# Sharing sixteen gather rows as 6 for u and 10 for v in a two-layer backbone with expert retrieval

**Profiler page.** The page is one execution under the profiler, slowest core; times in us unless marked ns, Lnnn a source line. Parts: engine busy times, 40 slices in busy tenths (PEclk is TensorE's granted clock), DMA queues, the critical chain, the costliest instruction groups (busy, mean ns, idle before and its releaser), DMA issues.

```text
span 2599.7 us, 21455 instructions
## 1 busy us (share of the span) xinstructions
PE 1432.5 (55%) x6942; PEld 633.8 (24%) x6942; DVE 1535.0 (59%) x3968; ACT 335.8 (13%) x660; POOL 1488.4 (57%) x1546
## 2 busy tenths in 40 slices
PE   7896763466657554455344533469865434443343
PEld 3456420123314331122101101027553000100000
DVE  1327769769755655655675654417286776477452
ACT  2321201122201100010001000015111000000000
POOL 0003757777766675555677667610047777777773
PEclk9998886777878876677666766579877556556656
DMA  9716999999999999999999999941279999999996
GB/s 347 261 49 259 405 406 408 407 409 371 407 406 407 406 403 405 404 405 403 404 409 409 405 404 409 377 164 34 92 283 397 409 409 409 409 409 407 410 409 261
DMA packets 282573, 928.49 MB, mean 357 GB/s; under 512 B 27600, under 2 KB 28384, under 8 KB 282208
## 3 DMA queue, kind: packets, MB, share of 16 engines
q0 software_dynamic: 221184, 805.40, 78.4%
q1 hardware_dynamic: 61280, 121.73, 12.8%
HBM read 925.98 MB, written 1.05 MB: 357 GB/s over the span
## 4 chain that ended last, share of the span: by engine, by line
DMA 31%; PE 23%; POOL 23%; DVE 11%; issue 10%; ACT 2%; SPq 0%; POOLq 0%; DVEq 0%; ACTq 0%
DMA RING<-in_p_v,IDV 23%; POOL RING L609 23%; DMA RING<-in_p_u,IDX 7%; PE acc L1165 7%; DVE RING L693 4%; PE wk L1365 4%; PE wk L1227 4%; PE wk L1350 3%; PE wk L1151 1%; PE wk L1194 1%; PE wk L1309 1%; PE acc L1267 1%; DVE TI L682 1%; ACT HT L1021 1%; DMA RING<-in_ada_w 1%
## 5 line engine op out<-in xcount | busy, mean ns | idle before, releaser
L693 DVE SCALAR_TENSOR_TENSOR RING<-RING,acc 128x1024 f32<-128x1024 f32 x768 | 920.2, 1219 | 571.5 <-DMA RING<-in_p_u,IDX 527.5
L1165 PE MATMUL acc<-RING,ST 128*32 128x512 f32 x3072 | 629.2, 963 | 990.1 <-DMA RING<-in_p_v,IDV 987.3
L609 POOL DMA_INDIRECT RING<-in_p_u,IDX x768 | 738.6, 962 | 667.9 <-DVE WG L957 404.2
L609 POOL DMA_INDIRECT RING<-in_p_v,IDV x768 | 748.2, 974 | 425.6 <-PE acc L1165 219.1
L1165 PEld LDWEIGHTS acc<-RING,ST 128*32 128x32 f32 x3072 | 122.3, 149 | 1396.2 <-issue 1384.2
L1365 PE MATMUL wk<-HT,WR 128*128 128x256 f32 x768 | 183.6, 403 | 25.9 <-DMA WR<-in_p_w_q 23.9
L1365 PEld LDWEIGHTS wk<-HT,WR 128*128 128x128 f32 x768 | 155.7, 204 | 58.9 <-issue 32.9
L1227 PE MATMUL wk<-WR,HT 128*128 128x512 f32 x256 | 119.4, 624 | 6.1 <-DMA WR<-in_o_w_in 3.9
L1124 ACT ACTIVATE GA<-A 128x16 f32<-128x16 f32 x48 | 10.3, 215 | 705.2 <-DVE RING L693 705.0
L1397 PE MATMUL wk<-SELW,WE 128*128 128x512 f32 x96 | 75.8, 881 | 40.0 <-DVE WE L714 40.0
L1126 ACT ACTIVATE ST<-wk 128x512 f32<-128x512 f32 x48 | 28.7, 597 | 388.4 <-PE wk L1397 388.4
(11 more groups left out here) (177 smaller groups left out, 1528.6 us busy)
## 6 DMA issues: line engine op xcount, KB each, us to landing
WR<-in_ada_w SPq DMA_DIRECT2D x31, 1024.0 KB, 14.9
WR<-in_p_w_q SPq DMA_DIRECT2D x24, 1024.0 KB, 10.3
RING<-in_ada_w SPq DMA_DIRECT2D x17, 1024.0 KB, 13.6
WR<-in_o_w_in SPq DMA_DIRECT2D x14, 1024.0 KB, 11.6
RING<-in_p_u,IDX POOLq DMA_INDIRECT x768, 11.8
RING<-in_p_v,IDV POOLq DMA_INDIRECT x768, 11.8
WR<-in_e_w_in SPq DMA_DIRECT2D x8, 1024.0 KB, 13.7
WR<-in_e_w_out SPq DMA_DIRECT2D x7, 1024.0 KB, 12.6
```

The lines of the kernel that those rows point to most:

```text
L609: pool.indirect_dma_start(out=ring[:, n % NU, :], out_offset=None, in_=tables[table], in_offset=bass.IndirectOffsetOnAxis(ap=rows, axis=0) ...
L693: nc.vector.scalar_tensor_tensor(out=U[:, s % NU, :], in0=U[:, s % NU, :], scalar=1.0, in1=acc[:, 1, :], op0=ALU.mult, op1=ALU.mult, accum ...
L1165: ins = nc.tensor.matmul(acc[32 * g:32 * g + 32, 0, hf * 512:hf * 512 + 512], ST[:, c % 2, s, :], V[:, s % NV, hf * 512:hf * 512 + 512], s ...
```

**Starting point.**

| | before |
|---|---|
| median of three runs | 2602.95 us |
| profiled execution, its own time | 2601.51 us |
| span of its trace | 2599.7 us |
| TensorE matmul busy | 1432.5 us (55%) |
| VectorE busy | 1535.0 us (59%) |
| GpSimd busy | 1488.4 us (57%) |
| queue of the indirect transfers | 805.40 MB, 78.4% of 16 engines' span |
| moved over the span | 357 GB/s on the mean; 403 to 410 GB/s in the stretches of 20 us in which the DMA engines are full |
| chain that ended last | v transfers 23%, GpSimd issue line 23%, u transfers 7%, v matmuls 7% |

**Task.**

```python
def chunk(xc):                                   # xc (128, 1024)
    q = (xc @ w_q).reshape(128, 8, 256)
    s1, s2 = scores of the two halves of q against keys1, keys2      # (128, 8, 128) each
    v1, i1 = lax.top_k(s1, 16)
    v2, i2 = lax.top_k(s2, 16)
    cand = v1[..., :, None] + v2[..., None, :]
    sv, si = lax.top_k(cand.reshape(128, 8, 256), 16)
    idx = i1[si // 16] * 128 + i2[si % 16]       # gathers along the last axis
    g = jax.nn.softmax(sv, axis=-1)
    u = u_tab[idx]
    a = gelu(einsum('chkd,cd->chk', u, xc))
    return einsum('chk,chkd->cd', g * a, v_tab[idx])
```

**Patch.** The sixteen rows of RING stay. Rows 0 to 5 now hold u, rows 6 to 15 hold v, in both layers. Each row has a semaphore of its own, and the number that a dot or a matmul waits for is worked out by `ring_row` when the program is built. A u row waits for the dot of six rows before it (before: eight), a v row for the matmul of ten rows before it (before: eight). The count of rows now begins anew with each layer; the first rows of layer 1 wait for all dots and matmuls of layer 0.

```diff
-NU = NV = 8
+NROWS = 16
+URING = (tuple(range(6)), tuple(range(6)))
+VRING = (tuple(range(6, 16)), tuple(range(6, 16)))
...
+def gathers(l):
+
+    return TOPK * PH * len(ORDER[l])
+
+
+def ring_row(rings, l, n):
+
+    r = rings[l][n % len(rings[l])]
+    before = sum(len(range(k[m].index(r), gathers(m), len(k[m]))) for m in range(l) for k in (URING, VRING) if r in k[m])
+    return r, before + n // len(rings[l]) + 1
...
-        u_in = [sem(f"u_in{i}") for i in range(NU)]
-        v_in = [sem(f"v_in{i}") for i in range(NV)]
+        row_in = [sem(f"row_in{i}") for i in range(max(r for ring in URING + VRING for r in ring) + 1)]
...
-            def gather_u(c, s):
-                if c > 0 or s >= NU:
-                    pool.wait_ge(dotted, c * TOPK + s - NU + 1)
+            def gather_u(l, c, s):
+                n = (c - 32 * l) * TOPK + s
+                if n >= len(URING[l]):
+                    pool.wait_ge(dotted, c * TOPK + s - len(URING[l]) + 1)
+                elif l > 0:
+                    pool.wait_ge(dotted, 32 * l * TOPK)
+                    pool.wait_ge(vsum, 32 * l * TOPK)
...
-            def gather_v(c, s):
-                if c > 0 or s >= NV:
-                    pool.wait_ge(vsum, c * TOPK + s - NV + 1)
+            def gather_v(l, c, s):
+                n = (c - 32 * l) * TOPK + s
+                if n >= len(VRING[l]):
+                    pool.wait_ge(vsum, c * TOPK + s - len(VRING[l]) + 1)
...
-                    dve.wait_ge(u_in[s % NU], 16 * (2 * c + s // NU + 1))
+                    r, uses = ring_row(URING, l, (c - 32 * l) * TOPK + s)
+                    dve.wait_ge(row_in[r], 16 * uses)
...
+                rows = [ring_row(VRING, l, (c - 32 * l) * TOPK + s) for s in range(4 * q, 4 * q + 4)]
...
-                for s in range(4 * q, 4 * q + 4):
-                    pe.wait_ge(v_in[s % NV], 16 * (2 * c + s // NV + 1))
+                for r, uses in rows:
+                    pe.wait_ge(row_in[r], 16 * uses)
```

More of the change, by code:

```diff
@@ L375, in program @@
         WR = sb("WR", [P, WSLOTS, KC // 2, CW])
-        RING = sb("RING", [P, NU + NV, D])
-        U, V = RING[:, 0:NU, :], RING[:, NU:NU + NV, :]
+        RING = sb("RING", [P, NROWS, D])
         G1B, G2B = BC[:, 0, :], (BC[:, 3, :], BC[:, 4, :])
@@ L518, in slot_rows, with row @@
             return RING[:, r:r + 2, :].rearrange("p a b -> p (a b)").rearrange("p (k n) -> p k n", k=KC // 2)
+        def row(r):
+            return RING[:, r, :]
         def block_used(name):
@@ L606, in _, with gather @@
             tables = {"u": t["p_u"].rearrange("l n d -> (l n) d"), "v": t["p_v"].rearrange("l n d -> (l n) d")}
-            def gather(table, ring, n, rows, slot_in):
-                pool.indirect_dma_start(out=ring[:, n % NU, :], out_offset=None, in_=tables[table],
-                                        in_offset=bass.IndirectOffsetOnAxis(ap=rows, axis=0)).then_inc(slot_in[n % NU], 16)
-            def gather_u(c, s):
-                if c > 0 or s >= NU:
-                    pool.wait_ge(dotted, c * TOPK + s - NU + 1)
-                col = (c % PH) * TOPK + s
-                gather("u", U, s, IDX[:, (c // PH) % 2, col:col + 1], u_in)
-            def gather_v(c, s):
-                if c > 0 or s >= NV:
-                    pool.wait_ge(vsum, c * TOPK + s - NV + 1)
+            def gather(table, rings, l, n, rows):
+                r, _ = ring_row(rings, l, n)
+                pool.indirect_dma_start(out=row(r), out_offset=None, in_=tables[table],
+                                        in_offset=bass.IndirectOffsetOnAxis(ap=rows, axis=0)).then_inc(row_in[r], 16)
+            def gather_u(l, c, s):
[5 more added lines that the diff above has]
+                    pool.wait_ge(vsum, 32 * l * TOPK)
+                col = (c % PH) * TOPK + s
+                gather("u", URING, l, n, IDX[:, (c // PH) % 2, col:col + 1])
+            def gather_v(l, c, s):
+                n = (c - 32 * l) * TOPK + s
+                if n >= len(VRING[l]):
+                    pool.wait_ge(vsum, c * TOPK + s - len(VRING[l]) + 1)
                 col = (c % PH) * TOPK + s
-                gather("v", V, s, IDV[:, (c // PH) % 2, col:col + 1], v_in)
+                gather("v", VRING, l, n, IDV[:, (c // PH) % 2, col:col + 1])
             def turned(l, c):
@@ L636, in _ @@
                     for s_ in range(4 * q, 4 * q + 4):
-                        gather_u(c, s_)
+                        gather_u(l, c, s_)
                     if c > 32 * l:
                         for s_ in range(4 * q, 4 * q + 4):
-                            gather_v(c - 1, s_)
+                            gather_v(l, c - 1, s_)
                 elif s[0] == "experts_end":
@@ L645, in _ @@
                     for s_ in range(TOPK):
-                        gather_v(c, s_)
+                        gather_v(l, c, s_)
         @block.vector
@@ L687, in topk16, with dots @@
                         after()
-            def dots(c, q):
+            def dots(l, c, q):
                 for s in range(4 * q, 4 * q + 4):
-                    dve.wait_ge(u_in[s % NU], 16 * (2 * c + s // NU + 1))
-                    nc.vector.scalar_tensor_tensor(out=U[:, s % NU, :], in0=U[:, s % NU, :], scalar=1.0,
+                    r, uses = ring_row(URING, l, (c - 32 * l) * TOPK + s)
+                    dve.wait_ge(row_in[r], 16 * uses)
+                    nc.vector.scalar_tensor_tensor(out=row(r), in0=row(r), scalar=1.0,
                                                    in1=acc[:, 1, :], op0=ALU.mult, op1=ALU.mult,
@@ L970, in _ @@
                         ready(("xin", l, tile))
-                    dots(chunk0(l, tile) + h, q)
+                    dots(l, chunk0(l, tile) + h, q)
                     if tile != ORDER[l][0] and (h, q) == (0, 3):
@@ L1151, in tr, with vsums @@
                 return nc.tensor.transpose(out, in_, ident[0:k, 0:k])
-            def vsums(c, q):
+            def vsums(l, c, q):
                 n, h = c // PH, c % PH
+                rows = [ring_row(VRING, l, (c - 32 * l) * TOPK + s) for s in range(4 * q, 4 * q + 4)]
                 if q == 0:
@@ L1165, in vsums @@
                         ins = nc.tensor.matmul(acc[32 * g:32 * g + 32, 0, hf * 512:hf * 512 + 512], ST[:, c % 2, s, :],
-                                               V[:, s % NV, hf * 512:hf * 512 + 512],
+                                               row(rows[g][0])[:, hf * 512:hf * 512 + 512],
                                                start=((h, q) == (0, 0)), stop=((h, q) == (PH - 1, 3)))
@@ L1401, in _ @@
                     if c > 32 * l:
-                        vsums(c - 1, q)
+                        vsums(l, c - 1, q)
                 elif kind == "experts_end":
@@ L1405, in _ @@
                     for q in range(4):
-                        vsums(c, q)
+                        vsums(s[1], c, q)
 INPUTS = ["x", "c", "ctx", "c_ctx", "ada_w", "ada_b", "norm1_g", "norm2_g", "final_g", "e_w_in", "e_q_norm_g",
```

**Effect.** Change in run time: +0.98%.

The changed kernel takes 2626.76 us, the median of seven runs (2624.79 to 2631.27), against 2601.43 us for the kernel before on the same chips: a ratio of 1.0098, 95% interval [1.0087, 1.0109]. It is slower by 25 us. The time lies in the predicted range and on the side held likeliest, but the predicted loss was 5 us.

What follows compares the result with a forecast made beforehand. The prediction took the transfers to bound the kernel where the change acts. From 2603 us it took 5 us off for the layer ends and added 10 us for late dots, giving 2608 us, range 2594 to 2632.

Steps and rivals of the forecast that it cites:

- the side held likeliest: Whole kernel: slower by over 0.2%, chance 0.42, against 0.29 for faster by over 0.2% and 0.29 for within 0.2%.
- The transfers bound both expert stages: Both expert stages: DMA engines full at 400 to 410 GB/s in most 20 us stretches; the split can't speed these.
- most of the 219 us of waits for v's matmuls were worth little: GpSimd's waits before v rows: the queue stays full behind most, so most of that relief is worth nothing.
- a relief at the ends of the layers: Layer ends, only v rows left: two of the last four issued earlier, 2.5 us off, about 5 us both layers.
- a loss at late dots: Expert stages: with six u rows GpSimd must see two more dots before each u; 10 us of dry queue.
- four stretches that were already dry: Stretches including 1940, 580 to 620 and 240 to 260 us: two rows more of dry queue each, 2.6 us, 10 us total.
- the places where VectorE is only nearly full: Stretches where VectorE is nearly but not fully busy: no loss from the two u rows was counted there.

**Why the prediction had the side right and the size wrong.**

**The main cause, as measured.** Giving u six rows instead of eight and v ten, in an order in which each stage's u rows are issued ahead of its v rows, costs 25 us (2601.4 to 2626.8 us). It is the sum of a cost and a gain: six rows for u alone, with v left at eight, took 2641.2 us, 40 us more, and v's two further rows brought back 14.5 us. A group is four u rows. With eight rows, two groups, it needs only dots of the group before the last. With six, the third and fourth row need dots of the group just before, and where these are late GpSimd stops in the middle of a group, with v rows that have room standing behind. Its waits for dots go from 56.3 to 302.7 us, the longest from 6.0 to 15.7 us. The transfers, the bound of the expert stages, run dry: amid layer 0's stage 15 instead of 4 stretches of 20 us are under 380 GB/s.

**Shown by runs.** The new code with the old split took 2601.8 us: the semaphores cost nothing. Issuing the v rows first, with six and ten rows, took 2597.4 us: the six rows cost 25 us only in the order in which the v rows stand behind their wait. That order with eight and eight took 2611.7 us, so the order isn't a gain by itself. In one table (the kernel before took 2601.4, 2601.0 and 2599.5 us beside these runs):

| us | eight and eight | six and ten |
|---|---|---|
| u rows first | 2601.8 | 2626.8 |
| v rows first | 2611.7 | 2597.4 |

In these four, the faster split is the one that gives room to the kind issued first, whose wait holds the other kind back; that this is the reason is argued from the code and the waits. With the v rows first, GpSimd has up to four more v rows on their way when it stops for a dot, 5.1 us of transfers at 1.28 us each, and its longest stop for a dot is 6.0 us instead of 15.7. VectorE's idle time at the place of the longest stop also fell, from 12.8 to 4.1 us, so those rows aren't the whole of it.

**Where it is lost and gained.** A layer's expert stage falls into the part up to the start of its last dot, and the end, where only v rows are left. The times are from one trace of each kernel, in us; "last dot" is the start of it:

| u and v rows | 8 and 8 (before) | 6 and 8 | 6 and 10 | 6 and 10 in layer 1 alone |
|---|---|---|---|---|
| layer 0, first gather to last dot | 1463.5 | 1500.5 | 1499.8 | 1463.2 |
| from there to layer 1's first gather | 215.8 | 213.3 | 207.1 | 213.2 |
| layer 1, first gather to last dot | 657.8 | 660.3 | 660.5 | 662.9 |
| from there to the end | 44.2 | 44.2 | 37.7 | 38.5 |

Two traces of the old split, in the old and the new code, differ by up to 2.7 us in a row of this table. Six u rows cost 36 to 37 us up to layer 0's last dot. Ten v rows instead of eight change nothing there beyond that difference; they shorten the ends, by 6 to 9 us each.

**What was right.** The transfers bound both expert stages at about 400 to 410 GB/s, and most of the 219 us of waits for v's matmuls were worth little: 188 of them vanished, and the kernel grew slower. A wait of GpSimd costs only what is left of it after the transfers in flight have been served. At 867 us GpSimd stopped for 15.67 us and the DMA engines were short only from 880 us on, by about 4 us in all (shares of 0.44, 0.68 and 0.94 of 1.03 in three windows of 4 us). The two opposed terms, a relief at the ends of the layers and a loss at late dots, both exist, and the loss is the larger, as forecast.

**The step that failed: the price of the two u rows.** The prediction put this loss at four stretches that were already dry, 2.6 us each, 10 us, and at nothing for the places where VectorE is only nearly full. It measured 40 us (six rows for u, eight for v: 2641.2 us). The four themselves did about what was forecast: they fell from 366 to 270, 363 to 299, 332 to 307 and 320 to 282 GB/s, together 11 us at 409 GB/s. The rest lay where nothing was put: eleven more stretches of layer 0 fell under 380 GB/s. The 20 us stretches had hidden them because each was full or nearly so, most at a DMA share of 1.03. Full says that the queue didn't run dry; it doesn't say how close it was. At the place of the largest stop VectorE had been idle even longer in the kernel before, 14.2 us, and eight rows covered it.

**The other term: the relief at the ends.** It was put at 2.5 us a layer, two issues of GpSimd, 5 us in all. It measured 14.5 us, the difference between eight and ten v rows beside six for u. At layer 1's end GpSimd's stops of 6.08, 4.91 and 3.95 us became 1.75 and 5.55 us, 7.6 us less. With the new split in layer 1 alone the kernel changed by -1.0 to +3.6 us: that layer's end became 5.7 us shorter and the part before it 5.1 us longer, so the relief didn't show. Both terms were about a third or a quarter of what was measured and stood on opposite sides, and the range reached to 2632 us; that 2626.8 us lies in it owes something to luck.

**Late dots are not a matter of VectorE's busy share.** The prediction looked for late dots where VectorE is busy 19 of 20 us. At the largest stop VectorE was idle for 12.83 us: in its order the weights of a chunk stand ahead of the next dots, these need the gelu, the gelu stands on ScalarE behind evictions of scores, and the scores take 16 us on TensorE. A choice of 6.6 us followed. The 9.5 us stop at 587 us is of the same kind: VectorE was idle for 9.96 us, until TensorE had turned the next tile's tokens. In or just before each of the eight longest stops, 7.6 to 15.7 us, VectorE stood idle for 7.5 us or more, up to 16.0 us. All eight stand in layer 0, where such work of the later tiles and of layer 1 is filled in; the run with the new split in layer 1 alone bounds that layer's share of the loss at 3.6 us.

**Why v isn't simply the side that can spare rows either.** With eight rows for u and six for v the kernel took 2778.0 us, with six for u and eight for v 2641.2 us. V rows are freed four at a time and only once all four have landed, so six v rows stop GpSimd all along both stages (434.0 us of waits for matmuls, in 180 stops).

**What stays open.** How much of the 25 us belongs to the score blocks and how much to choices and turned tiles wasn't separated: no run took one of these away. No run gave v its ten rows at the ends of the layers alone, where nearly all of their gain was made. The sums of dry time are read from windows of 20 us and aren't a count of causes.

The Trainium skill, in "DMA: Bandwidth & Descriptors", section "Anatomy of one DMA — SWDGE (gpsimd) path", gives one such transfer a fixed part of about 2.0 us and the bytes at 436e9 per second; an estimate by that page for 0.52 MB is 3.2 us. The traces' shortest time from issue to landing was 4.2 us before and 5.2 us after, and the median 11.8 us before and 9.3 us after: most of the time here is taken to be the queue of other rows, which the page's single transfer doesn't have. The Trainium skill's "Perfetto Trace Analysis", section "DMA Instruction — SWDGE (GPSIMD)", says that the profiler's end of such an instruction is when the descriptors are made, not when the data has moved; the trace agrees, with 0.94 us for the instruction and at least 4.2 us to landing.

**What to carry to other kernels.**

When one engine issues two streams in a fixed order, count each ring in groups as its rows are freed, and give the spare rows to the stream whose wait comes first, or issue first the one with the room: in this kernel six and ten cost 25 us in one order and none in the other. Before you move buffers towards the longer wait, ask whether the transfers ran dry behind it; here 188 of 219 us of waits for matmuls went away, but v's two further rows brought only 14.5 us, nearly all of it at the ends of the layers, while the dots' 56 us of waits became 303 us. A stretch that is full says nothing of its margin: look for the longest idle time of each consumer, busy or waiting, and compare it with what the rows in flight cover.

**What the runs showed of the hardware.**

With sixteen rows in flight or in use a row took 11.8 us from issue to landing (median), though one landed in as little as 4.2 us; with the changed split the median was 9.3 us and the kernel slower. A shorter landing was here a sign of a thinner queue, not of faster transfers: the stretches with a DMA share of 1.03 or more moved 400 to 411 GB/s before the change and after it, and 395 to 412 GB/s in the other runs. With six v rows most stretches stayed below 400 GB/s.
